# Gated convolution values laid out as pairs of tokens in 4-byte words, with one run of products a step and halo copies on ScalarE

### What does this kernel compute?

```python
def causal_dwconv(g, hist, w_dw, b_dw):          # depthwise, width 31; hist: the 30 rows before
    ext = jnp.concatenate([hist.astype(g.dtype), g], axis=1)
    y = lax.conv_general_dilated(ext, w_dw[:, None, :], window_strides=(1,), padding='VALID',
                                 dimension_numbers=('NWC', 'WIO', 'NWC'), feature_group_count=D_CONV)
    return y + b_dw, ext[:, -CONV_HIST:]

def conformer_conv_layer(x, hist, g_norm, w_pw1, w_dw, b_dw, ln_g, ln_b, w_pw2):
    h = rmsnorm(x, g_norm)                       # D_MODEL = D_CONV = 1024
    z = h @ w_pw1                                # (B, L, 2*D_CONV)
    glu = z[..., :D_CONV] * jax.nn.sigmoid(z[..., D_CONV:])
    c, new_hist = causal_dwconv(glu, hist, w_dw, b_dw)
    c = jax.nn.silu(layernorm(c, ln_g, ln_b))
    return x + c @ w_pw2, new_hist
```

### What was edited?

`glT` and `glnat` hold the same bf16 values, but each two of them are moved as one 4-byte word: `DVE.transpose` now works on 256 words where it worked on 512 halves. `glT` becomes channel-major on the free axis (`[32, 54]`: 32 channels, 54 token blocks in three groups of 18, each with two blocks of halo in front), so that a convolution product reads runs of 16 neighbouring elements. For this the normed input of the first projection is written with the tokens of a tile interleaved in pairs, and the transpose back undoes it. The 128 products of a step are one run, after the sigmoid part of tile 1. The halo blocks are copied by ScalarE (`first_edges`, `own_edges`) rather than by GpSimd.

```diff
--- before.py
+++ after.py
@@ -233,9 +234,11 @@
     u = wview(31848, [4, 512], F32)
     st6, mv, vr = wview(40040, [4, 6], F32), wview(40136, [4, 2], F32), wview(40168, [4], F32)
-    glT = [wview(3200 * j, [50, 32], BF16) for j in range(2)]
-    cw = [wview(o, [32, 2, 64], BF16) for o in (6400, 40960)]
-    es = [wview(14592 + 1024 * j, [NSEQ, 32], BF16) for j in range(2)]
+    glT = [wview(3456 * j, [32, 54], BF16) for j in range(2)]
+    glW = [wview(3456 * j, [32, 27], F32).bitcast(I32) for j in range(2)]
+    cw = [wview(o, [32, 2, 64], BF16) for o in (6912, 40960)]
...
@@ -595,7 +599,7 @@
         for s in range(2):
             load_cw(l, s)
         for j in range(2):
-            POOL.e.memset(glT[j][:, 1, :], 0.0).then_inc(*zeroed.up((l, j)))
+            POOL.e.memset(glT[j][:, :, 0], 0.0).then_inc(*zeroed.up((l, j)))
     def pool_times(l, h, x, g):
         POOL.wait_ge(*croot.at((l, h, x)))
...
@@ -624,10 +628,6 @@
     def pool_c(l):
         for s in range(16):
             h, m = s // 8, s % 8
-            if h:
-                POOL.wait_ge(*conv.at((l, s - 2)))
-                POOL.wait_ge(*edge.at((l, m)))
-                POOL.e.tensor_copy(glT[s % 2][:, 1, :], last[:, m, :]).then_inc(*edged.up((l, m)))
             if s > 1:
                 POOL.wait_ge(*conv.at((l, s - 2)))
                 load_cw(l, s)
@@ -636,8 +636,6 @@
                 if m + 2 < 8:
                     POOL.wait_ge(*tin.at((l, s, "s")))
                     load_es(l, m + 2)
-                POOL.wait_ge(*tin.at((l, s, 1)))
-                POOL.e.tensor_copy(last[:, m, :], glT[s % 2][:, 33, :]).then_inc(*edge.up((l, m)))
             if s in (12, 13):
                 pool_times(l, 0, 0, 2 * (s - 12) + 1)
             if s == 14:
...
@@ -869,27 +867,29 @@
                 ins = mm8(smp(psum[:, b, :])[:, m, :], lambda k: w[:, k, :], lambda k: at(4)[:, k, :])
             ins.then_inc(*acc.up((l, "s")))
-        def convolve(s, part):
+        def convolve(s):
             h, m = s // 8, s % 8
-            g, w, n = glT[s % 2], cw[s % 2], 48 if h == 0 else 32
-            if part == 0:
-                for bank in range(3, 7):
-                    pe_take(("cv", l, s, bank), tout, (l, s), bank)
-                PE.wait_ge(*d_cw[s % 2].at((l, s)))
-                PE.wait_ge(*tin.at((l, s, 1)))
-                PE.wait_ge(*(edged.at((l, m)) if h else zeroed.at((l, s % 2))))
-            for q in range(8 * part, 8 * part + 8):
+            g, w, n = glT[s % 2], cw[s % 2], 3 if h == 0 else 2
+            for bank in range(3, 7):
+                pe_take(("cv", l, s, bank), tout, (l, s), bank)
+            PE.wait_ge(*d_cw[s % 2].at((l, s)))
+            PE.wait_ge(*tin.at((l, s, 1)))
+            PE.wait_ge(*edged.at((l, s)))
+            if h == 0:
+                PE.wait_ge(*zeroed.at((l, s % 2)))
+                PE.wait_ge(*tin.at((l, m, "s")))
+            for q in range(16):
                 for shift in range(2):
-                    width = 32 if shift else n
                     for i in range(2):
                         for j in range(2):
-                            rows, to = slice(64 * i, 64 * i + 64), slice(64 * j, 64 * j + 64)
-                            ins = PE.e.matmul(psum[to, 3 + 2 * i + part, 64 * (q % 8):64 * (q % 8) + width], lhsT=w[rows, 2 * q + j, shift, :],
-                                              rhs=g[rows, 2 - shift:2 - shift + width, 2 * q + j], start=(q % 8 == 0 and not shift),
+                            rows, cols = slice(64 * i, 64 * i + 64), slice(64 * (q % 8), 64 * (q % 8) + (32 if shift else 16 * n))
+                            to = psum[64 * j:64 * j + 64, 3 + 2 * i + q // 8, cols].rearrange("p (x e) -> p x e", e=16)
+                            blocks = g[rows, 2 * q + j, :].rearrange("p (x e) -> p x e", e=18)
+                            ins = PE.e.matmul(to, lhsT=w[rows, 2 * q + j, shift, :],
+                                              rhs=blocks[:, 0:2, 0:16] if shift else blocks[:, 0:n, 2:18], start=(q % 8 == 0 and not shift),
                                               stop=(q % 8 == 7 and shift == 1), skip_group_check=True)
-            if part == 1:
-                ins.then_inc(*conv.up((l, s)))
+            ins.then_inc(*conv.up((l, s)))
         def sums(h, x, square_bank):
...
@@ -912,8 +912,8 @@
                     b = pe_take(("s" if j else "c", l, s, x), freed, key, n % 3)
                     n += 1
                     mm8(psum[:, b, :], lambda k: w[:, k, :], lambda k: at(t)[:, k, :]).then_inc(*acc.up((l, s, x)))
-                    if s and x:
-                        convolve(s - 1, 1 - j)
+                    if s and x and j:
+                        convolve(s - 1)
             if s == 1:
                 pe_norm(("c", l, 2), 7)
             if s == 4:
...
@@ -934,8 +934,8 @@
         for o in range(8):
             group(0, o, (n + o) % 3)
-            if 1 <= o < 3:
-                convolve(15, o - 1)
+            if o == 1:
+                convolve(15)
             if o == 7:
                 sums(1, 0, 6)
         for o in range(8):
...
@@ -1119,6 +1119,25 @@
                 ACT.wait_ge(*glu.at((l, s - 1, x, "all") if s else (l, "s")))
             ACT.e.activation(out=sg[x], in_=psum[:, banks.of["s", l, s, x], :], func=AF.Sigmoid).then_inc(*sigm.up((l, s, x)))
+        def first_edges(s):
+
+            h, m, g = s // 8, s % 8, glT[s % 2]
+            if s > 1:
+                ACT.wait_ge(*conv.at((l, s - 2)))
+            ACT.wait_ge(*tin.at((l, s, 0)))
+            if h:
+                ACT.wait_ge(*edge.at((l, m)))
+                ACT.e.activation(out=g[:, :, 0], in_=last[:, m, :], func=AF.Copy).then_inc(*edged.up((l, s, "half")))
+            ACT.e.activation(out=g[:, :, 1:19:17], in_=g[:, :, 16:18], func=AF.Copy).then_inc(*edged.up((l, s, "tile")))
+
+        def own_edges(s):
+
+            h, m, g = s // 8, s % 8, glT[s % 2]
+            ACT.wait_ge(*tin.at((l, s, 1)))
+            if not h:
+                ACT.e.activation(out=last[:, m, :], in_=g[:, :, 35], func=AF.Copy).then_inc(*edge.up((l, m)))
+            ACT.e.activation(out=g[:, :, 19], in_=g[:, :, 34], func=AF.Copy).then_inc(*edged.up((l, s)))
+
         def mean_square(h, x):
             ACT.wait_ge(*lsum.at((l, h, x)))
             ACT.wait_ge(*bmean.at(l))
...
@@ -1150,9 +1169,12 @@
         ACT.wait_ge(*sacc.at((l, "s")))
         ACT.e.activation(out=sg[0], in_=psum[:, banks.of["s", l, "s"], :], func=AF.Sigmoid).then_inc(*sigm.up((l, "s")))
         for s in range(16):
+            if s:
+                own_edges(s - 1)
             sigmoid(s, 0)
             if s > 1:
                 square(s - 2)
+            first_edges(s)
             sigmoid(s, 1)
             if s in (0, 2):
                 act_squares(("c", l, 2 + s // 2), 0)
@@ -1168,6 +1190,7 @@
             if s in (12, 13, 15):
                 for c in range(4):
                     silu((s - 12) // 3, 4 * ((s - 12) % 3) + c)
+        own_edges(15)
         square(14)
         for c in range(4, 8):
             silu(1, c)
...
@@ -1250,6 +1273,8 @@
         out, x, r = at(key[2])[:, c, :], X[:, c, t.x0:t.x0 + t.n], norm_rt(key)
         if key[0] == "y":
             out = x
+        if key[0] == "c" and key[2] < 4:
+            out, x, r = out.rearrange("p (t y) -> p t y", y=2), x.rearrange("p (y t) -> p t y", y=2), r.rearrange("p (y t) -> p t y", y=2)
         DVE.wait_ge(*rooted.at(key))
         DVE.e.scalar_tensor_tensor(out=out, in0=x, scalar=pc(norm_gain(key) + c), in1=r, op0=ALU.mult, op1=ALU.mult
                                    ).then_inc(*normed.up(key + (c,)))
...
@@ -1448,11 +1473,12 @@
             e, g = es[m % 2], glT[m % 2]
             DVE.wait_ge(*d_es[m % 2].at((l, m)))
             DVE.wait_ge(*glu.at((l, "s")))
-            DVE.e.tensor_copy(e[:, :, 28:32], gl_s[:, m, :].rearrange("p (s j) -> p s j", j=4)).then_inc(*csamp.up((l, "new", m)))
+            DVE.e.tensor_copy(e[:, :, 28:32, :].rearrange("p a j y -> p a y j"),
+                              gl_s[:, m, :].rearrange("p (a y j) -> p a y j", y=2, j=4)).then_inc(*csamp.up((l, "new", m)))
             DVE.wait_ge(*csamp.at((l, "new", m)))
             if m > 1:
                 DVE.wait_ge(*conv.at((l, m - 2)))
-            DVE.e.transpose(out=g[:, 34:50, :], in_=e).then_inc(*tin.up((l, m, "s")))
+            DVE.e.transpose(out=glW[m % 2][:, :, 19:27].rearrange("p c a -> p a c"), in_=esW[m % 2]).then_inc(*tin.up((l, m, "s")))
         def gate(s, x):
...
@@ -1463,16 +1489,17 @@
             if s:
                 DVE.wait_ge(*tin.at((l, s - 1, x)))
             if h and x:
-                DVE.e.tensor_tensor(out=gl[:, m, :], in0=psum[:, b, 512 - HIST:512], in1=sg[x][:, 512 - HIST:512], op=ALU.mult
+                DVE.e.tensor_tensor(out=gl[:, m, :], in0=psum[:, b, 513 - 2 * HIST:512:2], in1=sg[x][:, 513 - 2 * HIST:512:2], op=ALU.mult
                                     ).then_inc(*glu.up((l, "new", m)))
```

(27 more changed lines are left out.)

### What does the profiler show before the change?

The page is one execution under the profiler, slowest core; times in us unless marked ns, Lnnn a source line. Parts: engine busy times, 40 slices in busy tenths (PEclk is TensorE's granted clock), DMA queues, the critical chain, the costliest instruction groups (busy, mean ns, idle before and its releaser), DMA issues.

```text
span 2741.5 us, 46452 instructions; the slowest of 8 cores (2732.7 to 2741.5 us)
## 1 busy us (share of the span) xinstructions
PE 2606.8 (95%) x18125; PEld 1244.1 (45%) x18125; DVE 1493.6 (54%) x2305; ACT 799.5 (29%) x1134; POOL 395.7 (14%) x364
## 2 busy tenths in 40 slices
PE   4999999999988999999999999999999799999997
PEld 1444444444543444444444444444455344444443
DVE  3876444345866654334577754443667576443355
ACT  3443111122435522111344321121322553211123
POOL 2320000000445200000033200000015630000000
PEclk8999999999999999999999999999999999999998
DMA  9229923040324703213040696224013452303003
GB/s 199 52 32 142 114 35 62 5 94 6 91 108 95 106 2 61 32 31 49 1 62 1 101 124 97 29 34 83 16 44 116 108 84 41 53 11 62 1 17 111
DMA packets 103781, 171.96 MB, mean 63 GB/s; under 512 B 26672, under 2 KB 68528, under 8 KB 98352
## 3 DMA queue, kind: packets, MB, share of 16 engines
q0 software_dynamic: 71808, 143.34, 31.3%
q1 hardware_dynamic: 31760, 25.65, 3.7%
HBM read 268.75 MB, written 30.91 MB: 109 GB/s over the span
## 4 chain that ended last, share of the span: by engine, by line
PE 84%; DVE 8%; issue 4%; DMA 2%; ACT 1%; DVEq 0%; POOL 0%; ACTq 0%; POOLq 0%
PE psum L699 77%; PE psum L931 4%; DVE A L1245 2%; PE psum L888 2%; DVE A L1254 1%; DMA ring<-c_w_pw 1%; DMA work<-wsTs 1%; DVE ring L1533 1%; DVE work L1347 0%; DVE work L1468 0%; DVE X L1254 0%; ACT work L1011 0%; DVE A L1352 0%; DVE A L1368 0%; PE psum L685 0%
## 5 line engine op out<-in xcount | busy, mean ns | idle before, releaser
L699 PE MATMUL psum<-A,ring 128*128 128x512 bf16 (+1 forms) x7808 | 1416.7, 342 | 24.0 <-DVE work L1347 6.4
L699 PEld LDWEIGHTS psum<-A,ring 128*128 128x128 bf16 x7808 | 648.1, 98 | 750.0 <-issue 45.8
L699 PE MATMUL psum<-work,ring 128*128 128x512 bf16 (+1 forms) x5120 | 928.7, 343 | 0.0
L1011 ACT ACTIVATE work<-psum 128x512 f32<-128x512 f32 x528 | 315.0, 597 | 1376.8 <-PE psum L699 1355.1
L1266 DVE TENSOR_TENSOR X<-psum,X 128x512 f32<-128x512 f32 x660 | 452.3, 689 | 456.8 <-PE psum L699 399.4
L1294 DVE TENSOR_TENSOR work<-psum,work 128x512 bf16<-128x512 f32 x528 | 362.1, 691 | 546.0 <-ACT work L1011 545.5
L699 PEld LDWEIGHTS psum<-work,ring 128*128 128x128 bf16 x5120 | 432.1, 98 | 484.6 <-issue 2.3
L1254 DVE SCALAR_TENSOR_TENSOR A<-X,pcols_sb,n_rt 128x512 bf16<-128x512 f32 x256 | 206.2, 829 | 12.4 <-ACT n_rt L996 12.4
L454 POOL DMA_DIRECT2D ring<-ffn_w x48 | 42.7, 892 | 1027.4 <-PE psum L699 895.2
L983 ACT ACTIVATE A<-X 128x2048 bf16<-128x2048 f32 (+1 forms) x81 | 140.2, 1760 | 44.1 <-DMA X<-xT 29.1
L931 PE MATMUL psum<-A,ring 128*128 128x512 bf16 x512 | 119.0, 392 | 24.9 <-DMA ring<-c_w_pw 17.3
(11 more groups left out here) (133 smaller groups left out, 976.2 us busy)
## 6 DMA issues: line engine op xcount, KB each, us to landing
ring<-ffn_w POOLq DMA_DIRECT2D x32, 1024.0 KB, 16.6
ring<-ffn_w POOLq DMA_DIRECT2D x16, 2048.0 KB, 17.0
work<-cwb POOLq DMA_DIRECT2D x32, 1024.0 KB, 5.2
cwb<-cw POOLq DMA_DIRECT2D x16, 1024.0 KB, 70.5
ring<-c_w_pw POOLq DMA_DIRECT2D x6, 2048.0 KB, 16.7
yT<-X SPq DMA_DIRECT2D x8, 1024.0 KB, 4.2
ring<-ab_w_in POOLq DMA_DIRECT2D x6, 1024.0 KB, 13.8
X<-xT SPq DMA_DIRECT2D x3, 2048.0 KB, 25.3
```

What stands on the lines that cost most here:

```text
L699: ins = PE.e.matmul(out, lhsT=lhs(k), rhs=rhs(k), start=(k == 0), stop=(k == 7), skip_group_check=True)
L1011: ACT.e.activation(out=rbs[n % 2], in_=psum[:, banks.of["h", l, q, ti, j], :], func=AF.Relu).then_inc(*relued.up((l, q, ti, j)))
```

### What were the times without the change?

| | |
|---|---|
| time, median of 3 | 2745.83 us (2744.57 to 2790.1) |
| profiled execution | 2742.67 us, its span 2741.5 us |
| PE busy | 2606.8 us (95%) |
| DVE busy | 1493.6 us (54%) |
| ACT busy | 799.5 us (29%) |
| POOL busy | 395.7 us (14%) |
| chain that ended last | PE 84%, DVE 8%, issue 4%, DMA 2%, ACT 1% |
| convolution products, 4096 of them (L888) | 78.3 us busy, 1.5% of the chain |

### What was expected?

VectorE was taken to bound first-half convolution steps, TensorE second-half ones. Savings of 18 us (second-half and opening steps) and 12 us (first-half), together 30, less 4 us for ScalarE's copies, gave about 26 us less: 2720 us, range 2698 to 2748.

### What happened to the run time?

The edit hardly moved the run time (+0.48%).

The changed kernel took 2755.73 us (median of 5) against 2744.61 us of the kernel before on the same chip: a ratio of 1.0048, 95% interval 1.0036 to 1.006. It is slower, by 11 to 13 us, and lies above the forecast range of 2698 to 2748 us.

What follows compares the result with a forecast made beforehand.

Steps and rivals of the forecast that it cites:

- the second switch between product kinds: TensorE's convolution steps: the second switch is counted within the expected 0.9 us less a step.
- the 26 us of the forecast: Whole kernel: 18 us and 12 us of savings, together 30, less 4 us taken back for ScalarE's copies.
- If the four quarters work at once, this is the strided read, and reading runs takes away most of it: Convolution products: 1.4 ns a column of four products comes from strided reads; reading runs helps give 0.9 us less a step.
- In the second half of each layer TensorE bounds a step: Second-half convolution steps: four groups of some 1.8 us and two parts of 1.05 us, 9.3 us in all.
- the ten a layer of the forecast: Second-half and opening steps, 20 in all, each 0.9 us less, 18 us together.
- 256 words should take some 0.36 us: VectorE's transposes, first-half steps: 0.36 us for 256 words against 711 ns for 512 halves, 1.05 us less a step.
- The 12 us that the prediction drew from the first half of a layer: 12 first-half steps, bound by VectorE, times 1.0 us less from faster transposes, which TensorE then just allows.
- over 1 us of slack: ScalarE's halo copies, behind VectorE twice a step: estimated slack before TensorE needs the result.
- 4 us taken back: Deduction from the 30 us of savings because ScalarE's copies put it behind VectorE twice a step.
- The way to the other side that the prediction named: Slower outcome, about 2756 us: 22 us lost on norm instructions, only the transposes' 12 us gained.
- two conditions: For 2756 us: paired reads double the norm's instructions (32 at 0.7 us more), and products are bound by issue, not reads.

### Why was the prediction wrong?

The main cause of the outcome is the run of 128 products. It feeds TensorE 256 instructions in 1.15 us, faster than they are supplied, and TensorE stopped 11 times in the two convolution stages for 1.6 to 3.1 us, 24.1 us together (2.4 us before). With the products put back in two parts of 64, and all else of the change kept, the kernel took 0.9962 times the time before (0.9948 to 0.9976), against 1.0048 (1.0036 to 1.006) for the change as it is. With nothing but the one run added to the kernel before, it took 1.0101 (1.0078 to 1.0125). That the stops are the supply of instructions is read from two things: the 16 KB packet of the instruction queue, which shows 2.2 to 2.4 us before TensorE goes on at the stops where it was looked for closely, and the distances between the stops, which are all a little under one or four times 256 instructions. No run varied the supply by itself.

The prediction failed in pricing the run: it booked "the second switch between product kinds" as a saving and the joining of the two parts as free. The table says where TensorE's time went in the two stages, from the first convolution product to the first product of the second projection, added up from the timelines of the slowest cores (us). 0.219 us is what a 128x512 product took from 761 to 779 us of the changed kernel, at clock 1.00; all 926 of the two stages would take 203 us at that, the same in each kernel and left out of the rows.

| | before | changed | changed, in two parts | before, in one run |
|---|---|---|---|---|
| convolution products | 69.4 | 37.2 | 39.8 | 67.4 |
| stops with no semaphore to wait for | 2.4 | 24.7 | 5.2 | 20.5 |
| 128x512 products beyond 0.219 us each (clock below 1.00) | 5.9 | 25.9 | 13.2 | 23.6 |
| waits for VectorE | 16.8 | 18.2 | 21.4 | 21.9 |
| waits for ScalarE | 3.1 | 9.4 | 8.3 | 0.9 |
| waits for the second projection's weights | 17.3 | 18.9 | 21.0 | 12.3 |
| both stages | 317.5 | 336.5 | 313.3 | 348.5 |

The change as it is saved 32 us of products and paid 22 us of stops, 20 us of clock, 6 us of waits for ScalarE and 3 us of other waits, which makes the 19 us by which the stages grew. Of the clock's 26 us some 15 stand behind eight of the stops, and 8 behind waits for VectorE or ScalarE. With two parts 30 us of products were saved, and in these profiles waits, clock and short stops took back all but 4 us of them; by the ratio of the whole kernel the gain was 0.4%, about 10 us. So without the long stops too the change gives well under the 26 us of the forecast.

Point by point:

- "If the four quarters work at once, this is the strided read, and reading runs takes away most of it": right that reading runs makes the products faster, and undersized. The forecast was 0.9 us less a step. The 128 products of a step went from 2.1 to 2.5 us to 1.15 us, now the same for 32 columns as for 32 and 48. The Trainium skill, "SBUF — State Buffer", section "Door 1: The DMA port swizzle", notes that reads pay when each lands in another 16-byte line. This trace agrees: 78.3 us of products with 64 bytes between elements, 42.4 us with runs of 16 elements.
- "The second switch between product kinds included": this is the step that failed. The prediction booked the single run as a small gain. It did not ask what else the group of 1.8 us between the two parts did; by the runs, it gave the instructions time to arrive. The price is the 22 us of stops and a large part of the 20 us of clock: after a stop of 2.28 us the granted clock was 0.64 from 752.5 to 757 us, and 32 projection products took 8.77 us for 7.07.
- "In the second half of each layer TensorE bounds a step", 9.3 us in all: this failed too, and the trace of the kernel before shows it. Of the steps of layer 1's second half only the 9th and the 14th took 9.2 to 9.3 us there. The 10th to 13th took 11.0 to 11.9 us, with TensorE waiting for VectorE or ScalarE, and with two parts they took 10.6 to 12.6 us: nothing came through. About 1 us a step came through in five steps of layer 1 (the first two and the 7th to 9th), not in the ten a layer of the forecast.
- "256 words should take some 0.36 us": failed. They take 0.68 us, since they are written 27 words apart; written in contiguous rows they would take 0.45 us, so even then not half. The 12 us that the prediction drew from the first half of a layer did not come: with the stops mostly gone, the 4th to 6th step of layer 1 still take 9.7 to 10.6 us, bound by VectorE (9.9 to 10.5 before), and TensorE's gain there turned into a wait of 1.8 us a step.
- ScalarE's copies, "over 1 us of slack", 4 us taken back: near in size, 6 us more of waits for ScalarE. The slack was not there in two of the last steps of each layer, where ScalarE also takes roots and squares and TensorE waits 0.92 and 3.10 us (layer 1) for the copy. With the copies on GpSimd instead the kernel was no faster (1.0106).
- The way to the other side that the prediction named, 2756 us through norm instructions that read in pairs 1 KB apart, met the measured number by accident: those instructions took 1417 ns for 1406. Of its two conditions neither came true.

### What carries over to other kernels?

Many small products in a row are a cost of their own: count the instructions, with their weight loads, against the time in which they run, and put long products between the short ones. 256 instructions in 1.15 us stopped TensorE for 1.6 to 3.1 us in 11 places, and in 2.1 to 2.4 us still for up to 3.6 us; 128 instructions in 0.6 us with eight long products behind them stopped it for 1.2 us at most. And before a term is booked for a faster engine, ask which engine bounds each kind of step: here some steps gave 1 us each and those bound by VectorE or ScalarE nothing. Moving work to an engine also moves what that engine issues later: with the halo copies on GpSimd, a load of weights that lies on the longest chain was issued later, and TensorE waited 8 us more for it.

### What did the runs show of the hardware?

- TensorE's 11 long stops (1.6 us and more) came at fixed places of its instruction stream, 123 or 124 or 498 or 499 products with their weight loads apart, and it went on 2.2 to 2.4 us after a 16 KB packet of the instruction queue where this was looked at.
- A stop was longer in one pair of runs when bulk DMA traffic was in flight. It lasted 2.28 us with the queues idle, and 3.65 us after the same 110 products with 1 MB of weights being loaded, where the instruction packet showed only behind that load.
- TensorE works through 64x64 products with a weight load each at 9.0 ns a pair (1.15 us for 128) whether 32 columns or 32 and 48 mixed stream, once the reads are contiguous; with elements 64 bytes apart it was 16 ns for 32 columns and 19 ns for 32 and 48 mixed.
- VectorE's transpose took the same for 512 elements of 2 bytes and of 4 bytes (0.71 us). Moving pairs as words saves 0.26 us of 0.71 us where the rows are written contiguously, and 0.03 us where neighbours are written 27 words apart.
